# A hybrid attention and mixture-of-experts layer on one core: earlier expert loads, one engine for the remaining parts, picks summed by TensorE

## The chip, the cores and the metric

One core of a Trainium2 chip runs the whole program. The metric is the device time in microseconds (us) of one execution; the median of 3 runs of the kernel before is 2163.66 us (2160.02 to 2170.53). The profile is one execution of its own, with 2164.76 us, of which 2163.0 us lie between the first and the last instruction (the span).

The engines: TensorE (PE; PEld are its weight loads), VectorE (DVE), ScalarE (ACT), GpSimd (POOL) and SyncE (SP, which issues most transfers). Each runs its own instructions in order; between engines, semaphores order the work.

## What is computed

One layer with four parallel token mixers, followed by a mixture of experts and a layer norm. The change touches only the mixture of experts and the norm behind it. Cut to these (16 experts, 2 per token, blocks of 128 tokens, D = 1024, 256 hidden columns per expert):

```python
def expert_block(args):
    x_blk, e = args
    h = jax.nn.silu(x_blk @ w_exp_gate[e]) * (x_blk @ w_exp_up[e])
    return h @ w_exp_down[e]
...
y = zeros((n_tok + 1, dm)).at[slot_tok].add(yb * slot_w[:, None])   # 2 weighed results per token
...
x = layer_norm(DEEPNORM_ALPHA * x + (1.0 + gate_f) * y, ln2_g, ln2_b)
```

## The kernel before, in words

**The blocks.** Tokens are sorted into blocks of 128 for one expert each. With 2048 assignments and 16 experts at most 31 blocks are needed; the loop runs all `NB` = 31. For each block, `block_expert` has the expert, `block_new` whether it differs from the block before, and `block_slot` which of two buffers holds its weights. Blocks that come last and have no tokens repeat the last expert. `blocks()` writes blocks 0 to 3 out, puts 4 to 29 into a hardware loop of two blocks an iteration, and block 30 behind it. The two parities of b have their own buffers (`r`).

**One block.** Gate and up are 128 x 1024 times 1024 x 512. To keep float32 accuracy with float32r matmuls, rows and weights are split into a leading part (`XT_hi`, `e_hi`) and the remaining part (`XT_lo`, `e_lo`), and three products are summed: 24 matmuls in `gate_up` (L1257 to L1259). The work by engine, in the order of its instructions:

- SyncE, `load_weights` (L881): reads three registers, waits until `gate_up(b-2)` is done (`gu_ready`), loads gate and up (1 MB each, L890), waits until `down(b-2)` is done (`down_ready`), loads down (1 MB, L895). The transfers are conditional on `block_new`.
- GpSimd: gathers the rows of block b+1 by index (L1697), then makes the second half of the remaining part of the weights, `rest_of_experts` (L1703).
- TensorE, `pe_block`: transposes the rows of b+1 (`rows_T`, L1240), `gate_up(b)`, `down(b-1)` (8 float32 matmuls, L1275), and `hidden_T(b)` (two transposes, L1265), which waits for the silu of b.
- ScalarE, `act_block`: copies the leading part of the rows of b+1 (L1521) and of its weights in two halves (`leading_experts`, L1528), then the sigmoid of b (L1542), the copy of the transposed hidden rows (L1546), and issues the store of the results of b-1 (L1532).
- VectorE, `dve_block`: the remaining part of the rows of b+1 (L2172), the first half of the remaining part of its weights (`rest_of_experts`, L2176), the two multiplications of the silu of b (L2188, L2192), and the results of b-1 (L2168).

`gate_up` waits for VectorE's half (`w_split`) at its start and for GpSimd's (`w_split_pool`) before its fifth of eight steps.

**The last layer norm.** After the loop GpSimd gathers, for each of 8 groups of 128 tokens, the two results of each token into four buffers (L1722); a buffer is free again when the group two before has been added. ScalarE weighs the first pick (L1559), VectorE adds the weighed second (L2206) and x times alpha (L2212), takes the statistics (L2214, L2215), and with ScalarE's square root (L1569) makes scale and shift (L2217, L2218). ScalarE normalizes (L1571), GpSimd multiplies by the gain (L1735), VectorE adds the bias (L2222), SyncE stores (L905).

Of the kernel before, what the change touches and what calls it, by code (L numbers as in the profile page):

```python
# [7 lines left out]
F32 = mybir.dt.float32  # L8
# [5 lines left out]
P = 128  # L14
# [303 lines left out]
def build(nc, t, out, scratch):  # L318

    ctx = ExitStack()  # L320
    with ctx:
# [3 lines left out]
        def sem(name):  # L325
            return ctx.enter_context(nc.semaphore(name))
# [163 lines left out]
        w_landed = [sem(f"w_landed{i}") for i in range(3)]  # L490
        w_hi, w_split, w_split_pool = sem("w_hi"), sem("w_split"), sem("w_split_pool")
        piece_ready, piece_hi, lo_ready, v_ready = (sem(n) for n in ("piece_ready", "piece_hi", "lo_ready", "v_ready"))
# [43 lines left out]
        pick_in = [sem(f"pick_in{i}") for i in range(4)]  # L536
        y_added = sem("y_added")
        first_weighed = sem("first_weighed")
        ln_var, ln_sd, ln_shift = sem("ln_var"), sem("ln_sd"), sem("ln_shift")
        normed, scaled = sem("normed"), sem("scaled")  # L540
        fin_ready = sem("fin_ready")
# [48 lines left out]

        picks = attn_[:, 0:4, :]
        ln_cols = small[:, 80:80 + 32].rearrange("p (r n) -> p r n", r=4)
# [19 lines left out]
        def expert_half(raw_or_split, half):  # L612
            return raw_or_split[:, 2 * S * half:2 * S * (half + 1)]

        def raw_half(eng, b, half):
# [5 lines left out]
        def refill(b):  # L621

            return not isinstance(b, int) or b >= 2
# [16 lines left out]
        def _(sp):  # L640
# [239 lines left out]

            def load_weights(b, r, least):  # L881
# [4 lines left out]
                slot = sp.value_load(block_slot[0:1, at], min_val=0, max_val=1)  # L886
                if refill(b):
# [11 lines left out]
            blocks(sp, load_weights)  # L899
            sp.wait_ge(gu_ready, NB)  # L900
# [10 lines left out]
        def _(pe):  # L911
# [378 lines left out]
            blocks(pe, pe_block)  # L1290
            down(NB - 1, 0, pe_slot(NB - 1))


        @block.scalar
        def _(act):
# [239 lines left out]
            def act_block(b, r, least):  # L1535
# [11 lines left out]
                if least >= 1:  # L1547
                    store_results(b - 1, 1 - r)

            take_rows(0, 0, 0)  # L1550
            leading_experts(0, 0)
            blocks(act, act_block)
            store_results(NB - 1, 0)
            def weigh_first(j):
                q = 2 * (j % 2)
                act.wait_ge(pick_in[q], 16 * (j // 2 + 1))
                if j >= 4:
                    act.wait_ge(out_done[j % 4], 16 * (j // 4))
                fn(SR[:, j % 4, :], picks[:, q, :], ACT.Copy, scale=topw[:, j:j + 1]).then_inc(first_weighed, 1)  # L1559

            weigh_first(0)
            for turn in range(NT + 1):
                if turn + 1 < NT:
                    weigh_first(turn + 1)
                if turn >= 1:
                    j = turn - 1
                    c = ln_cols[:, j % 4, :]
                    act.wait_ge(ln_var, j + 1)
                    fn(c[:, 2:3], c[:, 1:2], ACT.Sqrt, bias=epsc[:]).then_inc(ln_sd, 1)  # L1569
                    act.wait_ge(ln_shift, j + 1)  # L1570
                    fn(SR[:, j % 4, :], SR[:, j % 4, :], ACT.Identity, scale=c[:, 3:4], bias=c[:, 4:5]).then_inc(normed, 1)  # L1571


        @block.gpsimd
        def _(pool):
# [124 lines left out]

            def rest_of_experts(b, r):
                pool.wait_ge(w_hi, count(b, 2, HI0))
                nc.gpsimd.tensor_tensor(expert_half(e_lo[r], 1), raw_half(pool, b, 1), expert_half(e_hi[r], 1).bitcast(F32),  # L1703
                                        ALU.subtract).then_inc(w_split_pool, 1)
# [12 lines left out]
            def gather_picks(j):  # L1717
                for m in range(2):
                    c = 2 * j + m
                    if m == 0 and j >= 2:  # L1720
                        pool.wait_ge(y_added, j - 1)
                    nc.gpsimd.indirect_dma_start(picks[:, c % 4, :], None, scratch["yb"],  # L1722
                                                 bass.IndirectOffsetOnAxis(ap=dest_idx[:, 8 * m + j:8 * m + j + 1], axis=0)
                                                 ).then_inc(pick_in[c % 4], 16)

            gather_picks(0)
            gather_picks(1)
            pool.wait_ge(rows_in, 96)
            for turn in range(NT + 1):
                if turn + 2 < NT:  # L1730
                    gather_picks(turn + 2)
                if turn >= 1:
                    y = SR[:, (turn - 1) % 4, :]
                    pool.wait_ge(normed, turn)
                    nc.gpsimd.tensor_tensor(y, y, rows[4], ALU.mult).then_inc(scaled, 1)  # L1735


        @block.vector
        def _(dve):
# [439 lines left out]
            dve.wait_ge(x1_out, 16 * NT)  # L2179
            rest_of_rows(0, 0)  # L2180
            rest_of_experts(0, 0)

# [16 lines left out]

            for turn in range(NT + 2):  # L2200
                if turn < NT:
                    y = SR[:, turn % 4, :]
                    q = 2 * (turn % 2) + 1
                    dve.wait_ge(pick_in[q], 16 * (turn // 2 + 1))
                    dve.wait_ge(first_weighed, turn + 1)
                    v.scalar_tensor_tensor(y, picks[:, q, :], topw[:, 8 + turn:9 + turn], y, ALU.mult, ALU.add).then_inc(y_added, 1)  # L2206
                if 1 <= turn <= NT:
                    j = turn - 1
                    y, c = SR[:, j % 4, :], ln_cols[:, j % 4, :]
                    dve.wait_ge(y_added, j + 1)  # L2210
                    dve.wait_ge(xr_in[j % 2], 16 * NT)
                    step(v.scalar_tensor_tensor(y, x1_again[:, j, :], ALPHA, y, ALU.mult, ALU.add))  # L2212
                    for hf in range(2):
                        step(v.bn_stats(stats[:, 0, hf, :], y[:, hf * HALF:(hf + 1) * HALF]))  # L2214
# [4 lines left out]
                if turn >= 2:  # L2219
                    y = SR[:, (turn - 2) % 4, :]  # L2220
                    dve.wait_ge(scaled, turn - 1)
                    v.tensor_tensor(y, y, rows[5], ALU.add).then_inc(fin_ready, 1)  # L2222
# [31 lines left out]
```

## Time and profile before

| what | value |
|---|---|
| median of 3 runs | 2163.66 us |
| the profiled execution | 2164.76 us, span 2163.0 us |
| TensorE busy | 1729.1 us (80% of the span) |
| VectorE busy | 1171.6 us (54%) |
| ScalarE busy | 685.2 us (32%) |
| GpSimd busy | 503.9 us (23%) |
| expert loop, first `gate_up` to the end of the last `down` | about 1608 to 2081 us |
| last layer norm | about 2081 to 2163 us |

The page's shares are means over stages with different limits: attention and the projections take up to about 1580 us, and nothing there is touched. The views read here: the windows (busy time of each engine in a stretch, with granted clock and DMA), the waits (who waited for whom, in total), the chain that ended last in order of time, and the timeline (instructions of one engine with their start, duration and, in square brackets, the idle time before them and what ended it). "issue" is time in which an engine waited for nothing that the profile shows.

### The profile page before, as it was taken

What the parts mean: (1) busy time and instruction counts of PE and PEld (TensorE: products, weight loads), DVE (VectorE), ACT (ScalarE), POOL (GpSimd) and SP (SyncE); (2) the same over time, 40 slices, a digit from 0 to 9 for tenths busy, and PEclk for the clock granted to TensorE, in tenths of its full rate; (3) what the DMA queues carried; (4) which work ended last, traced back from release to release, by engine and by line L of the source; (5) the groups of instructions that cost most, each with busy time, mean ns of one, the idle gap of its engine ahead of it and who ended that gap; (6) DMA issues with size and microseconds to landing.
All of it is one profiled execution on the core that took longest, in us unless ns stands there. A gap on an engine that the chain in (4) does not pass through costs nothing.

```text
span 2163.0 us, 24096 instructions
## 1 busy us (share of the span) xinstructions
PE 1729.1 (80%) x8019; PEld 1313.8 (61%) x8020; DVE 1171.6 (54%) x2043; ACT 685.2 (32%) x1314; POOL 503.9 (23%) x352
## 2 busy tenths in 40 slices
PE   2887699898998866879999999999647667777840
PEld 2566577786877655668888888844235445555520
DVE  5449988989899676361233333244363233333337
ACT  1233234334444454551121211111223233333322
POOL 0001132333333012430000000013123333344425
PEclk9998799999999888999999999999858878878875
DMA  9163566779695632122121212033136736453354
GB/s 296 66 166 70 145 184 181 187 203 224 168 208 153 95 81 71 40 64 71 49 68 49 68 49 68 13 121 130 56 107 205 246 123 208 163 192 126 126 194 155
DMA packets 264842, 280.58 MB, mean 130 GB/s; under 512 B 65448, under 2 KB 216800, under 8 KB 264704
## 3 DMA queue, kind: packets, MB, share of 16 engines
q1 hardware_dynamic: 241232, 220.54, 35.9%
q0 software_dynamic: 10336, 37.55, 5.8%
q10 hardware_dynamic: 13176, 21.21, 3.4%
q8 instruction: 57, 0.93, 0.2%
q14 instruction: 41, 0.34, 0.1%
HBM read 266.27 MB, written 67.77 MB: 154 GB/s over the span
## 4 chain that ended last, share of the span: by engine, by line
PE 55%; DVE 19%; DMA 10%; issue 7%; ACT 5%; SPq 2%; POOL 1%; DVEq 0%; ACTq 0%; POOLq 0%
PE psS L1149 5%; PE psS L1150 5%; PE psS L1151 5%; PE psS L1204 5%; DMA oT<-in_w_exp_up 5%; DVE isel L1834 3%; PE psS L1275 3%; DVE top L1833 3%; PE pb L943 2%; PE pb L944 2%; PE pb L945 2%; PE psT L1091 2%; PE pb L1257 2%; PE pb L1258 2%; DVE isel L1850 2%
## 5 line engine op out<-in xcount | busy, mean ns | idle before, releaser
L1703 POOL TENSOR_TENSOR ring_r<-oT,uT_r 128x2048 fp32r<-128x2048 f32 x31 | 151.9, 4899 | 260.6 <-ACT uT_r L1528 251.6
L1149 PE MATMUL psS<-uhi_r,ring_r 128*128 128x512 f32 x512 | 200.5, 392 | 3.6 <-DVE ring_r L1989 3.6
L1150 PE MATMUL psS<-uT_r,ring_r 128*128 128x512 f32 x512 | 200.2, 391 | 0.0
L1151 PE MATMUL psS<-uhi_r,ring_r 128*128 128x512 f32 x512 | 200.2, 391 | 0.0
L1366 ACT ACTIVATE SR<-SR,negm 128x128 f32<-128x128 f32 (+7 forms) x192 | 108.4, 565 | 273.8 <-DVE negm L1875 271.5
L943 PE MATMUL pb<-uhi_r,ring_r 128*128 128x512 f32 x384 | 164.2, 428 | 11.4 <-DVE ring_r L1776 11.4
L1833 DVE MAX8 top<-isel 128x8 f32<-128x384 f32 (+5 forms) x192 | 170.8, 890 | 2.5
L1834 DVE MATCH_REPLACE8 isel<-top,isel 128x384 f32<-128x384 f32 (+5 forms) x192 | 168.1, 876 | 0.0
L2176 DVE TENSOR_TENSOR ring_r<-oT,uT_r 128x2048 fp32r<-128x2048 f32 x31 | 73.1, 2357 | 165.5 <-ACT uT_r L1528 162.9
L945 PE MATMUL pb<-uhi_r,ring_r 128*128 128x512 f32 x384 | 154.4, 402 | 0.0
L944 PE MATMUL pb<-uT_r,ring_r 128*128 128x512 f32 x384 | 153.9, 401 | 0.0
L1528 ACT ACTIVATE uT_r<-oT 128x2048 fp32r x62 | 115.0, 1904 | 120.5 <-DMA oT<-in_w_exp_up 111.6
L1679 POOL TENSOR_TENSOR uhi<-ring,uhi 128x1024 f32<-128x1024 f32 x8 | 18.7, 2340 | 547.6 <-DVE ring L2032 547.6
L1486 ACT ACTIVATE SR<-psS 128x1024 f32<-128x1024 f32 x32 | 32.9, 1029 | 350.5 <-PE psS L1151 350.5
L1091 PE MATMUL psT<-PT,attn 128*64 128x128 f32 x560 | 100.1, 298 | 25.9 <-ACT oT L1392 14.6
L1257 PE MATMUL pb<-uT_r,attn_r 128*128 128x512 f32 x248 | 111.6, 450 | 3.1 <-DVE ring_r L2176 1.8
L1275 PE MATMUL psS<-isel,nb 128*128 x248 | 111.5, 592 | 0.6 <-issue 0.6
L1149 PEld LDWEIGHTS psS<-uhi_r,ring_r 128*128 128x128 f32 x512 | 96.8, 189 | 24.0 <-issue 3.8
L1150 PEld LDWEIGHTS psS<-uT_r,ring_r 128*128 128x128 f32 x512 | 96.8, 189 | 20.2
L1151 PEld LDWEIGHTS psS<-uhi_r,ring_r 128*128 128x128 f32 x512 | 96.7, 189 | 20.2
L1258 PE MATMUL pb<-ring_r,attn_r 128*128 128x512 f32 x248 | 106.5, 430 | 0.0
L1259 PE MATMUL pb<-uT_r,SR_r 128*128 128x512 f32 x248 | 105.3, 424 | 0.0
(330 smaller groups left out, 3818.0 us busy)
## 6 DMA issues: line engine op xcount, KB each, us to landing
ring<-in_w_in SPq DMA_DIRECT2D x63, 512.0 KB, 3.9
oT<-in_w_exp_gate SPq DMA_DIRECT2D x31, 1024.0 KB
oT<-in_w_exp_up SPq DMA_DIRECT2D x31, 1024.0 KB
isel<-in_w_exp_down SPq DMA_DIRECT2D x31, 1024.0 KB
block_results<-attn ACTq DMA_DIRECT2D x31, 512.0 KB, 3.3
attn_r<-qk_leading SPq DMA_DIRECT2D x52, 256.0 KB, 5.4
attn_r<-qk_remaining SPq DMA_DIRECT2D x51, 256.0 KB, 6.0
qk_leading<-oT_r SPq DMA_DIRECT2D x48, 256.0 KB, 3.0
```

The lines of the kernel that those rows point to most:

```text
L943: mm(o, whi, hi, start=(k == 0), stop=False)
L944: mm(o, whi, lo, start=False, stop=False)
L945: last = mm(o, wlo, hi, start=False, stop=(k == KT - 1))
L1149: mm(o, whi, hi, start=(k == 0), stop=False)
L1150: mm(o, whi, lo, start=False, stop=False)
L1151: last = mm(o, wlo, hi, start=False, stop=(k == KT - 1))
L1257: mm(pb[r][:], hi, whi, start=(k == 0), stop=False)
L1258: mm(pb[r][:], hi, wlo, start=False, stop=False)
L1275: last = mm(psS[r][:, c * HALF:(c + 1) * HALF], HT[:, r, f * P:(f + 1) * P], down_all[:, slot, f * S + c * HALF:f * S + (c + 1) * HALF], s ...
L1703: nc.gpsimd.tensor_tensor(expert_half(e_lo[r], 1), raw_half(pool, b, 1), expert_half(e_hi[r], 1).bitcast(F32), ALU.subtract).then_inc(w_sp ...
L1833: step(v.max(top8[:], acc))
L1834: step(v.match_replace(acc, top8[:], acc, TAKEN))
```

## The change

**Loads.** `load_weights` becomes `load_gate_up` and `load_down`. SyncE now goes, for each block b, through gate and up of b+1 and then down of b. Gate and up of a block no longer wait for `gate_up` of two blocks back, but for the split of its weights (`w_split`, counted twice a block); each of the two functions reads the three registers for itself.

**Split.** GpSimd's half of the remaining part goes to VectorE, behind VectorE's own half and ahead of the silu of the block before; the registers for both halves are read ahead of the first wait. GpSimd only gathers in the loop. For block 0, ScalarE and VectorE split the weights ahead of the rows.

**Picks.** Each of the 16 picks has a buffer of its own (the raw and remaining weights are dead by then); up to four gathers are in flight. VectorE makes, ahead of the rows of block 0, 16 diagonal matrices of the choice weights and one of alpha. After the last `down`, TensorE sums the two picks of a group through the diagonals in PSUM, for the first three groups together with alpha times x. VectorE takes the statistics of these three straight from PSUM; for the other five it adds alpha times x first. The multiplication by the gain moves from GpSimd to VectorE, and ScalarE's weighing is gone.

```diff
-                if refill(b):
-                    sp.wait_ge(gu_ready, b - 1)
+            def load_gate_up(b, r):
+                new, e, slot = load_of(b)
+                if refill(b):
+                    sp.wait_ge(w_split, count(b, 2, SPLIT0 - 4))
...
+            def load_down(b, r):
+                new, e, slot = load_of(b)
                 if refill(b):
                     sp.wait_ge(down_ready, b - 1)
...
+            def load_block(b, r, least):
+                if least < NB - 1:
+                    load_gate_up(b + 1, 1 - r)
+                load_down(b, r)
+
+            load_gate_up(0, 0)
+            blocks(sp, load_block)
...
-                pe.wait_ge(w_split, b + 1 + SPLIT0)
+                pe.wait_ge(w_split, count(b, 2, SPLIT0 - 1))
...
-                        pe.wait_ge(w_split_pool, b + 1)
+                        pe.wait_ge(w_split, count(b, 2, SPLIT0))
...
+            def add_picks(j):
+                for m in range(2):
+                    c = 2 * j + m
+                    pe.wait_ge(pick_in[c % 4], 16 * (c // 4 + 1))
+                    for hf in range(2):
+                        last = mm(pick_sum(j)[:, hf * HALF:(hf + 1) * HALF], choice_diag[m][:, j * P:(j + 1) * P],
+                                  picks[c][:, hf * HALF:(hf + 1) * HALF], start=(j >= N_SUMMED and m == 0), stop=(m == 1))
+                last.then_inc(picks_summed, 1)
...
-            def pool_block(b, r, least):
-                if least < NB - 1:
-                    gather_rows(b + 1, 1 - r, least + 1)
-                rest_of_experts(b, r)
-
-            gather_rows(0, 0, 0)
-            blocks(pool, pool_block)
+            blocks(pool, gather_rows)
...
+            for c in range(2 * NT):
+                j, m = c // 2, c % 2
+                if c >= 4:
+                    pool.wait_ge(pick_in[c % 4], 16 * (c // 4))
+                nc.gpsimd.indirect_dma_start(picks[c], None, scratch["yb"],
...
             def rest_of_experts(b, r):
+                first, third = raw_half(dve, b, 0), raw_half(dve, b, 1)
                 dve.wait_ge(w_hi, count(b, 2, HI0 - 1))
-                v.tensor_tensor(expert_half(e_lo[r], 0), raw_half(dve, b, 0), expert_half(e_hi[r], 0).bitcast(F32), ALU.subtract
+                v.tensor_tensor(expert_half(e_lo[r], 0), first, expert_half(e_hi[r], 0).bitcast(F32), ALU.subtract
                                 ).then_inc(w_split, 1)
+                dve.wait_ge(w_hi, count(b, 2, HI0))
+                v.tensor_tensor(expert_half(e_lo[r], 1), third, expert_half(e_hi[r], 1).bitcast(F32),
+                                ALU.subtract).then_inc(w_split, 1)
...
+            for turn in range(NT + 1):
+                y = SR[:, (turn - 1) % 4, :]
                 if turn < NT:
+                    j, c = turn, ln_cols[:, turn % 4, :]
+                    dve.wait_ge(picks_summed, j + 1)
+                    if j < N_SUMMED:
+                        full = pick_sum(j)
+                    else:
+                        full = SR[:, j % 4, :]
+                        if j >= 4:
+                            dve.wait_ge(out_done[j % 4], 16 * (j // 4))
+                        v.scalar_tensor_tensor(full, x1_again[:, j, :], ALPHA, pick_sum(j), ALU.mult, ALU.add
+                                               ).then_inc(x1_added, 1)
+                        dve.wait_ge(x1_added, j + 1 - N_SUMMED)
                     for hf in range(2):
+                        step(v.bn_stats(stats[:, 0, hf, :], full[:, hf * HALF:(hf + 1) * HALF]))
                     v.bn_aggr(c[:, 0:2], stats[:, 0, :, :].rearrange("p a b -> p (a b)")).then_inc(ln_var, 1)
+                if turn >= 1:
+                    dve.wait_ge(normed, turn)
+                    step(v.tensor_tensor(y, y, rows[4], ALU.mult))
+                if turn < NT:
                     dve.wait_ge(ln_sd, j + 1)
...
```

## Rows read from the trace of the kernel before

**Rows 1.** Windows, the expert loop: length, busy time by engine, PEclk, DMA share, GB/s.
```profile
1608.00:2081.00 473.00, 355.39 (x1286) 245.77 (x1286) 168.12 (x154) 162.56 (x152) 185.89 (x89) 0.84 0.50 170
```

**Rows 2.** Waits in the loop: who waited for whom, us in total, times, longest.
```profile
PE pb L1265 <- DVE attn L2192: 92.5, 17, 13.0
ACT uT_r L1528 <- DMA oT<-in_w_exp_up: 111.6, 13, 14.0
```

**Rows 3.** Chain in order of time, one load: start, us, what.
```profile
1680.38 0.38 SPq L895
...
1683.47 0.39 SPq L890
...
1694.93 1.92 ACT uT_r L1528
```

**Rows 4.** Windows of 2 us, columns as in rows 1.
```profile
1684.00:1686.00 2.00, 2.00 (x11) 1.65 (x10) 0.55 (x1) 0.00 (x0) 0.00 (x0) 1.00 1.03 403
...
1694.00:1696.00 2.00, 0.00 (x0) 0.00 (x0) 0.00 (x0) 1.07 (x1) 0.00 (x0) 0.50 1.01 398
```

**Rows 5.** Timeline of TensorE: start, us, line, operands, count, idle before and releaser.
```profile
1666.46 0.69 PE L1265 MATMUL pb<-ident_sb,attn 128*128 128x128 f32 x2 [10.00 <-DVE attn L2192]
1668.45 1.97 PE L1240 MATMUL psT<-ident_sb,attn 128*128 128x128 f32 x8 [1.31 <-issue]
...
2030.41 0.38 PE L1265 MATMUL pb<-ident_sb,attn 128*128 128x128 f32 x2
...
2036.98 3.59 PE L1275 MATMUL psS<-isel,nb 128*128 x8
2041.32 0.44 PE L1265 MATMUL pb<-ident_sb,attn 128*128 128x128 f32 x2 [0.75 <-DVE attn L2192]
2043.44 1.27 PE L1240 MATMUL psT<-ident_sb,attn 128*128 128x128 f32 x8 [1.68 <-issue]
...
2054.89 0.38 PE L1265 MATMUL pb<-ident_sb,attn 128*128 128x128 f32 x2
```

**Rows 6.** Timeline of ScalarE and of VectorE in the same iteration.
```profile
2035.41 3.71 ACT L1528 ACTIVATE uT_r<-oT 128x2048 fp32r x2 [1.77 <-issue]
...
2045.67 3.71 ACT L1528 ACTIVATE uT_r<-oT 128x2048 fp32r x2
...
2038.18 2.29 DVE L2176 TENSOR_TENSOR ring_r<-oT,uT_r 128x2048 fp32r<-128x2048 f32 x1 [3.28 <-ACT uT_r L1528]
2040.39 0.41 DVE L2188 TENSOR_TENSOR attn<-pb,attn 128x256 f32<-128x256 f32 x1
```

**Rows 7.** Timeline of SyncE's issues ahead of block 4.
```profile
1631.99 0.38 SPq L895 DMA_DIRECT2D isel<-in_w_exp_down  x1
...
1649.24 0.39 SPq L890 DMA_DIRECT2D oT<-in_w_exp_gate  x1
```

**Rows 8.** Groups by line, VectorE before the loop: count, busy us, mean ns.
```profile
L2148 DVE TENSOR_SCALAR SR<-SR,PT 128x128 f32<-128x128 f32 x16 | 4.5, 278 | 0.0
```

**Rows 9.** Timeline of the last layer norm.
```profile
2095.55 1.28 DVE L2206 SCALAR_TENSOR_TENSOR SR<-attn,PT,SR 128x1024 f32<-128x1024 f32 x1 [13.83 <-DMA attn<-block_results,dest_idx]
...
2119.40 3.17 POOL L1735 TENSOR_TENSOR SR<-SR,uhi 128x1024 f32<-128x1024 f32 x1 [1.36 <-ACT SR L1571]
2120.29 3.36 DVE L2212 SCALAR_TENSOR_TENSOR SR<-uT,SR 128x1024 f32<-128x1024 f32 x1
...
2123.69 1.42 DVE L2214 BATCH_NORM_STATS2 stats<-SR 128x6 f32<-128x512 f32 x2
...
2128.37 3.36 DVE L2212 SCALAR_TENSOR_TENSOR SR<-uT,SR 128x1024 f32<-128x1024 f32 x1
...
2151.26 1.22 DVE L2212 SCALAR_TENSOR_TENSOR SR<-uT,SR 128x1024 f32<-128x1024 f32 x1
...
2158.62 1.22 DVE L2222 TENSOR_TENSOR SR<-SR,uhi 128x1024 f32<-128x1024 f32 x1 [2.59 <-POOL SR L1735]
```

**Rows 10.** DMA issues by line: us to landing, the picks.
```profile
attn<-block_results,dest_idx POOLq DMA_INDIRECT x16, 5.6
```

More of the change, by code:

```diff
@@ L588, in stand, with pick_sum, normed_from @@
             eng.wait_ge(phase, 5 * n)
-        picks = attn_[:, 0:4, :]
+        picks = [oT_[:, c // 2, c % 2, :] for c in range(8)] + [ring_[:, c, :] for c in range(8)]
+        choice_diag = [uhi_[:, 5 + m, :] for m in range(2)]
+        alpha_ident = PT[:, 0, HALF:HALF + P]
+        N_SUMMED = 3
+        def pick_sum(j):
+            return psT[:] if j % 3 == 2 else psS[j % 3][:]
+        def normed_from(j):
+            return pick_sum(j) if j < N_SUMMED else SR[:, j % 4, :]
         ln_cols = small[:, 80:80 + 32].rearrange("p (r n) -> p r n", r=4)
@@ L879, in _, with load_of @@
             sp.wait_ge(experts_ready, 1)
-            def load_weights(b, r, least):
+            def load_of(b):
                 at = bass.ds(b, 1)
@@ L886, in load_weights @@
                 slot = sp.value_load(block_slot[0:1, at], min_val=0, max_val=1)
+                return new, e, slot
+            def load_gate_up(b, r):
+                new, e, slot = load_of(b)
                 if refill(b):
-                    sp.wait_ge(gu_ready, b - 1)
+                    sp.wait_ge(w_split, count(b, 2, SPLIT0 - 4))
                 for c0, name in ((0, "w_exp_gate"), (FF, "w_exp_up")):
@@ L897, in load_weights @@
                              cond=new).then_inc(down_in[r], 16)
-            blocks(sp, load_weights)
+            def load_block(b, r, least):
[4 more added lines that the diff above has]
+            blocks(sp, load_block)
             sp.wait_ge(gu_ready, NB)
@@ L1291, in _, with add_x1 @@
             down(NB - 1, 0, pe_slot(NB - 1))
+            pe.wait_ge(diag_ready, 1)
+            pe.wait_ge(yb_ready, NB)
+            def add_x1(j):
+                if j == 0:
+                    for i in range(2):
+                        pe.wait_ge(xr_in[i], 16 * NT)
+                for hf in range(2):
+                    mm(pick_sum(j)[:, hf * HALF:(hf + 1) * HALF], alpha_ident, x1_again[:, j, hf * HALF:(hf + 1) * HALF],
+                       start=True, stop=False)
+            def add_picks(j):
+                for m in range(2):
+                    c = 2 * j + m
+                    pe.wait_ge(pick_in[c % 4], 16 * (c // 4 + 1))
+                    for hf in range(2):
+                        last = mm(pick_sum(j)[:, hf * HALF:(hf + 1) * HALF], choice_diag[m][:, j * P:(j + 1) * P],
+                                  picks[c][:, hf * HALF:(hf + 1) * HALF], start=(j >= N_SUMMED and m == 0), stop=(m == 1))
+                last.then_inc(picks_summed, 1)
+            for j in range(N_SUMMED):
+                add_x1(j)
+            for j in range(NT):
+                if 3 <= j < 3 + N_SUMMED:
+                    pe.wait_ge(normed, j - 2)
+                elif j >= 3:
+                    pe.wait_ge(x1_added, j - 2 - N_SUMMED)
+                add_picks(j)
         @block.scalar
@@ L1548, in act_block @@
                     store_results(b - 1, 1 - r)
+            leading_experts(0, 0)
             take_rows(0, 0, 0)
-            leading_experts(0, 0)
             blocks(act, act_block)
             store_results(NB - 1, 0)
[L1554 to L1571, printed above, removed]
+            fn(sd[:, 0:1], epsc[:], ACT.Sqrt)
+            for j in range(NT):
+                c = ln_cols[:, j % 4, :]
+                act.wait_ge(ln_var, j + 1)
+                fn(c[:, 2:3], c[:, 1:2], ACT.Sqrt, bias=epsc[:]).then_inc(ln_sd, 1)
+                act.wait_ge(ln_shift, j + 1)
+                fn(SR[:, j % 4, :], normed_from(j), ACT.Identity, scale=c[:, 3:4], bias=c[:, 4:5]).then_inc(normed, 1)
         @block.gpsimd
@@ L1699, in gather_rows @@
                                              ).then_inc(xg_in[r], 16)
[L1701 to L1704, printed above, removed]
-            def pool_block(b, r, least):
-                if least < NB - 1:
-                    gather_rows(b + 1, 1 - r, least + 1)
-                rest_of_experts(b, r)
-            gather_rows(0, 0, 0)
-            blocks(pool, pool_block)
+            blocks(pool, gather_rows)
             pool.wait_ge(yb_out[0], 16 * (NB // 2 + 1))
             pool.wait_ge(yb_out[1], 16 * (NB // 2))
[L1717 to L1727, printed above, removed]
-            pool.wait_ge(rows_in, 96)
[L1729 to L1735, printed above, removed]
+            pool.wait_ge(rows_in, 96)
+            for c in range(2 * NT):
[3 more added lines that the diff above has]
+                nc.gpsimd.indirect_dma_start(picks[c], None, scratch["yb"],
+                                             bass.IndirectOffsetOnAxis(ap=dest_idx[:, 8 * m + j:8 * m + j + 1], axis=0)
+                                             ).then_inc(pick_in[c % 4], 16)
         @block.vector
@@ L2174, in rest_of_experts @@
             def rest_of_experts(b, r):
+                first, third = raw_half(dve, b, 0), raw_half(dve, b, 1)
                 dve.wait_ge(w_hi, count(b, 2, HI0 - 1))
-                v.tensor_tensor(expert_half(e_lo[r], 0), raw_half(dve, b, 0), expert_half(e_hi[r], 0).bitcast(F32), ALU.subtract
+                v.tensor_tensor(expert_half(e_lo[r], 0), first, expert_half(e_hi[r], 0).bitcast(F32), ALU.subtract
                                 ).then_inc(w_split, 1)
+                dve.wait_ge(w_hi, count(b, 2, HI0))
+                v.tensor_tensor(expert_half(e_lo[r], 1), third, expert_half(e_hi[r], 1).bitcast(F32),
+                                ALU.subtract).then_inc(w_split, 1)
             dve.wait_ge(x1_out, 16 * NT)
+            rest_of_experts(0, 0)
+            dve.wait_ge(pool_out, 16 * (NT + 1))
+            v.tensor_scalar(alpha_ident, ident[:], ALPHA, None, ALU.mult)
+            for m in range(2):
+                for j in range(NT):
+                    last = v.tensor_scalar(choice_diag[m][:, j * P:(j + 1) * P], ident[:], topw[:, 8 * m + j:8 * m + j + 1],
+                                           None, ALU.mult)
+            last.then_inc(diag_ready, 1)
             rest_of_rows(0, 0)
-            rest_of_experts(0, 0)
             def dve_block(b, r, least):
@@ L2218, in _ @@
                     v.scalar_tensor_tensor(c[:, 4:5], c[:, 0:1], -1.0, c[:, 3:4], ALU.mult, ALU.mult).then_inc(ln_shift, 1)
-                if turn >= 2:
-                    y = SR[:, (turn - 2) % 4, :]
-                    dve.wait_ge(scaled, turn - 1)
+                if turn >= 1:
                     v.tensor_tensor(y, y, rows[5], ALU.add).then_inc(fin_ready, 1)
```

26 lines of the change are left out of this document (9 added, 17 removed).

## The prediction

> **What bounds the kernel now.** I read the page's chain first: its last 560 us alternate between TensorE and transfers of `w_exp_up`, and after 2081 us no matmul is left in it. So two stages count, the expert loop (31 blocks) and the last layer norm. In the loop TensorE, the busiest engine, works 355 of 473 us [rows 1]. The view of waits says where the rest goes: 92.5 us of TensorE's idle time, in 17 waits, lie before `hidden_T` (L1265) and end with VectorE's second multiplication, L2192 [rows 2]. VectorE is late because `dve_block(b)` puts the split of block b+1 ahead of the silu of block b, and that split waits for the weights of b+1: ScalarE, which makes its leading half, waits 111.6 us, in 13 waits, for the transfer [rows 2].
>
> The chain in order of time shows why a transfer is late [rows 3]. SyncE issues the down load at 1680.38 (it had waited for the `down` of two blocks back), reads its three registers again and issues gate at 1683.47, 3.1 us later; ScalarE starts on the weights at 1694.93, 11.5 us after the gate issue. So gate and up stand behind the wait of the down load ahead of them, and one block's matmuls are all that covers them.
>
> **Loads asked for earlier.** Before, gate and up of b+3 go out after `down(b)`; now gate and up of b+2 go out after the down load of b, which waits for `down(b-2)`: that is one block earlier by order. Their own wait changes from `gate_up` done to the split of two blocks back, which ends no later than that point by more than a microsecond or two. Queued behind this wait on SyncE is only the next down load, needed more than a block later. SyncE reads registers twice a block instead of once: 2 x 3.1 = 6.2 us, under the 12 of a block. Does a load then arrive in time? From `down(b-2)` to the point where ScalarE has taken the rows of b+2 is one block (13.1, below) and 3 us of transposes and copy, 16; less 3.1 for SyncE leaves 13, and a load takes 11.5 [rows 3]. Bandwidth: a block with a new expert moves 3 x 1.05 MB of weights and 2 x 0.52 of rows and results, 4.2 MB; at the 403 GB/s of a full stretch [rows 4] 10.4 us. So the loads leave the path, with 1.5 us of room, least where several experts of one block follow each other.
>
> **What is late next** is the loop without loads, which the trace shows at its end, where the last blocks repeat one expert [rows 5]. From `hidden_T` at 2030.41 to the next at 2041.32 are 10.91 us (0.75 of it waiting); then 2.12 to the row transposes at 2043.44 (1.68 of it the loop's edge, reported as issue); then 11.45 to `hidden_T` at 2054.89. An iteration of two blocks is 24.5 us. Before, 12 iterations from 1668.45 to 2043.44 take 31.25 each.
>
> **VectorE alone splits.** This puts a second split of 2.29 us [rows 6] on VectorE ahead of the silu, and takes its counterpart off GpSimd, on which no wait of TensorE ends. Odd half: ScalarE's first half ends at 2045.67 + 1.9 = 2047.6, two splits end at 2052.2, two multiplications of 0.42 at 2053.2, and TensorE comes only at 2054.89: nothing. Even half: ScalarE's first half ends at 2037.3. The register reads now stand ahead of the wait, so I let the first split start at 2037.4 instead of 2038.18; the second ends at 2042.0, where the silu started at 2040.39: +1.6, all of it on TensorE, which waited there already. If the reads are no earlier it is +2.3; if the edge of 1.68 overlaps it, 0. I take the worked case, 1.7 with semaphores: 26.2 us an iteration. Twelve are 314.4 instead of 375.0: **-60.6**.
>
> **Entry and end of the loop.** TensorE waits 10.00 us before `hidden_T` at 1666.46 [rows 5], for block 4. Its gate load went out at 1649.24; now at `down(0)`, 1631.99, + 3.1 = 1635.1 [rows 7]. 14 us earlier covers that wait; block 2's earlier load gives a little more, the second split takes as much: **-10**. From block 28 on, +2 for the last second splits. Ahead of block 0 stand 17 small multiplications for the diagonals, 0.28 us each [rows 8] = 4.8, but the split of block 0 moves ahead of its rows: +1, with -2 and +4 as ends. The loop in all: -60.6 - 10 + 2 + 1 = **-68**.
>
> **The last layer norm.** A turn on VectorE is 8.08 us (L2212 at 2120.29 and 2128.37) [rows 9]: two weighings (1.28 and 3.36), statistics 1.42 + 0.21, two small ones of 0.16, addition 1.22, gaps. The 3.36 stands beside GpSimd's multiplication of 3.17 at 2119.40; alone the same operation takes 1.22 (2151.26). After: TensorE weighs the picks, and GpSimd's multiplication comes to VectorE at 1.22 (the price of L2222). A turn with j >= 3: 1.22 + 1.42 + 0.21 + 1.22 + 0.32 + 1.22 + about 0.4 of gaps = 6.0; turns 1 and 2 read the sum from PSUM and skip one operation, 4.7; turn 0 about 2.6; the last two operations 2.6. Together 2.6 + 9.4 + 30 + 2.6 = 44.6. TensorE per turn: 4 float32 matmuls of 0.45 (8 take 3.59) [rows 5], 0.9 at half clock, 3.6 us at most, beside VectorE; the six for x1 fall into the wait for the first picks. These are there at 2095.55; two matmuls more make 2097.5. 2097.5 + 44.6 = 2142.1, where the last addition ends now at 2159.84: **-17.7**. The trace of before has no statistics read from PSUM: between 0 and 0.1 more for each of 22 reads, 2 us; I take 0: the operation at 2040.39 [rows 6] reads PSUM and takes 0.41 for 256 elements, a third of the 1.22 for 1024 out of SBUF. Picks: four in flight at 5.6 us [rows 10], and the issues between them, make about 28 us for 16, under 44.6.
>
> **Sum.** 2164.76 (the profiled execution; its span is 2163.0) - 68 - 17.7 = 2079; the median of the runs shown is 1.1 lower. I say 2080.
>
> **TensorE's clock.** The granted clock was 0.50 (1.2 GHz) from 1694 to 1696 us, after TensorE had stood idle, and 1.00 (2.4 GHz) in the busy stretch from 1684 [rows 4]. I keep the mix of the unloaded iteration, as the wait and the edge in it stay. The Trainium skill (TensorE: Matmul & The Clock Gate, Part 1) says that the clock follows how busy the engine has lately been. The rows agree; by that rule a loop with fewer waits might keep the upper level, and the sum would be that of rival (a).
>
> **Rivals.** (a) The clock stays up, or the second split is hidden by the edge. For it: TensorE's idle time shrinks from 118 to about 60 us. Against: the unloaded iteration has its waits too. Price: about 2 us an iteration, 13 x 2 = 26: 2054. 13%.
> (b) Loads still partly seen. For it: room of only 1.5 us, and stretches of new experts that ask for 8.4 MB an iteration. Against: those are few, and repeated experts between them let the loads catch up. If each of the 13 loads now waited for still comes 2.2 us late, +28: 2108. 20%.
> (c) The tail keeps its 8 us a turn, because picks or the exchange between VectorE and ScalarE set it: 2097. 6%.
> (d) Slower: loads are no earlier, since SyncE still stands at the down load's wait, and VectorE's second split comes in series behind every late load. It decides from the point at which the weights of b+1 land after `gate_up(b)` ends. Price: 17 waits x 2.35 = +40, less 17.7: 2187. That is also the case in which the change does not do what it says. 4%.
> The forecast itself, with its bounds (2062 to 2098): 57%.
>
> **Range and chances.** With (a), (b) and (c) the range is 2054 to 2112. Of this kernel about 0.5%, 11 us, can be told from no change: faster 0.94, same 0.02, slower 0.04.
>
> **What would show it.** In the changed profile: ScalarE's wait for `w_exp_up` under 20 us instead of 111.6; L1265's successor waiting 2 to 3 us in even blocks and not at all in odd ones; iterations with and without loads equal, near 26; L2212's successor at 1.22; turns of 6.0. Wrong would be: waits for the transfer still above 50 us, iterations near 30, or a second split that TensorE does not feel.

## The result, and the profile after

The changed kernel takes 2046.03 us (median of 4 runs, 2044.50 to 2050.08), the kernel before on the same chip 2165.89 us (2160.02 to 2170.53): a ratio of 0.9451 [0.9422, 0.9480], 120 us less. That is 34 us under the forecast of 2080 and 8 us under the lower end of its range. The sign was right; the size was not.

Where did it go? The profiled execution has a span of 2042.7 us. Two views split the difference of 120.3 us from 2163.0. The last results of the expert loop (the addition before the last layer norm, now L2193) start at 1979.12 us, against 2080.50 before: the loop gives 101.4, where 68 were forecast. From there to the end of the span it is 63.6 instead of 82.5 us: 18.9, where 17.7 were forecast. So the miss lies in the loop.

The windows view of the loop after, columns as in [rows 1]; below it two of the 2 us windows of [rows 4], by their times:

```profile
1608.00:1979.00 371.00, 324.68 (x1285) 219.51 (x1283) 230.75 (x182) 165.50 (x153) 32.01 (x55) 0.98 0.63 211
...
1684.00:1686.00 2.00, 2.00 (x9) 1.50 (x8) 1.97 (x1) 2.00 (x2) 0.00 (x0) 1.00 1.09 393
1694.00:1696.00 2.00, 2.00 (x11) 1.64 (x10) 0.48 (x1) 1.60 (x1) 0.26 (x1) 1.00 0.96 350
```

TensorE's idle time in the loop falls from 118 to 46 us, and its own busy time from 355.39 to 324.68 at about the same number of instructions: the same matmuls take 31 us less. The granted clock says why: 0.98 on the mean of the loop instead of 0.84 [rows 1]. The second of the short windows, in which TensorE stood at 0.50 before [rows 4], is now full at 1.00. The sum of my forecast had only a part of that: it took over the clock of the one unloaded iteration, and left a clock that stays up to rival (a).

The view of waits in the loop after (who waited for whom: us in total, times, longest); the first two answer to [rows 2], the third is the gap ahead of the row transposes:

```profile
PE pb L1294 <- DVE attn L2228: 8.8, 16, 2.2
...
ACT uT_r L1586 <- DMA oT<-in_w_exp_up: 3.2, 3, 1.5
...
PE psT L1269 <- issue: 35.6, 28, 1.7
```

TensorE's wait for the silu is down from 92.5 to 8.8 us, ScalarE's wait for the transfer from 111.6 to 3.2: the loads have left the path. The gap reported as issue is larger than before (20.8 us there); that is where most of the second split will be found.

SyncE's issues after, from the timeline (start, duration, line, operands), answer to [rows 3] and [rows 7]; the last line is ScalarE's copy of what is asked for at 1730.53:

```profile
1726.92 0.39 SPq L918 DMA_DIRECT2D isel<-in_w_exp_down  x1
1730.53 0.39 SPq L910 DMA_DIRECT2D oT<-in_w_exp_gate  x1
1731.13 0.56 SPq L910 DMA_DIRECT2D oT<-in_w_exp_up  x1
1738.84 0.09 SPq L918 DMA_DIRECT2D isel<-in_w_exp_down  x1
...
1742.59 3.72 ACT L1586 ACTIVATE uT_r<-oT 128x2048 fp32r x2
```

Gate still follows the down load by 3.6 us, but it is now the gate of the block after: ScalarE starts to split what is asked for at 1730.53 12.1 us later, without waiting for it, where the load of [rows 3] needed 11.5.

The last layer norm after, from the timeline of VectorE and of the engines that feed it, answers to [rows 9]:

```profile
1979.12 1.22 DVE L2193 TENSOR_TENSOR attn<-psS,uhi 128x1024 f32<-128x1024 f32 x1 [3.31 <-PE psS L1304]
...
1987.05 5.57 PE L1330 MATMUL psS<-uT,PT 128*128 128x512 f32 x8 [7.97 <-DMA uT<-x_rows]
1987.18 0.94 POOL L1758 DMA_INDIRECT oT<-block_results,dest_idx  x1 [53.21 <-DMA block_results<-attn]
...
1994.04 0.94 POOL L1758 DMA_INDIRECT oT<-block_results,dest_idx  x1 [0.92 <-DMA oT<-block_results,dest_idx]
...
1994.17 6.17 PE L1338 MATMUL psS<-oT,uhi 128*128 128x512 f32 x14
...
1997.81 1.43 DVE L2251 BATCH_NORM_STATS2 stats<-psS 128x6 f32<-128x512 f32 x2 [17.46 <-PE psS L1338]
...
2015.09 1.21 DVE L2247 SCALAR_TENSOR_TENSOR SR<-uT,psS 128x1024 f32<-128x1024 f32 x1
...
2016.34 1.42 DVE L2251 BATCH_NORM_STATS2 stats<-SR 128x6 f32<-128x512 f32 x2
...
2020.54 1.21 DVE L2247 SCALAR_TENSOR_TENSOR SR<-uT,psT 128x1024 f32<-128x1024 f32 x1
...
2038.38 1.23 DVE L2261 TENSOR_TENSOR SR<-SR,uhi 128x1024 f32<-128x1024 f32 x1
```

A turn is 5.45 us (2015.09 to 2020.54) instead of 8.08; the operation that took 3.36 beside GpSimd's multiplication takes 1.21 [rows 9]. Statistics cost 1.43 read from PSUM and 1.42 read from SBUF: the price of zero that I took holds.

### The profile page after: what moved, and what is told of

The parts are those of the page before. It is cut to its first block, busy times and chain, and to the rows that moved or that the text cites. A ratio compares the mean times of both kernels' runs of the same rounds, so it can differ in the third digit from the quotient of the medians.

```text
span 2042.7 us, 24613 instructions
## 1 busy us (share of the span) xinstructions
PE 1731.6 (85%) x8095; PEld 1301.4 (64%) x8096; DVE 1227.5 (60%) x2088; ACT 678.7 (33%) x1307; POOL 325.3 (16%) x312
## 4 chain that ended last, share of the span: by engine, by line
PE 58%; DVE 21%; issue 7%; DMA 6%; ACT 4%; SPq 2%; ACTq 1%; POOL 1%; DVEq 0%; POOLq 0%
PE psS L1178 6%; PE psS L1179 6%; PE psS L1180 6%; PE psS L1233 5%; DVE isel L1859 3%; DVE top L1858 3%; PE psS L1304 3%; PE pb L972 3%; PE pb L973 3%; PE pb L974 3%; PE psT L1120 2%; PE pb L1120 2%; DVE isel L1875 2%; PE psT L1103 2%; DMA oT<-in_w_exp_up 2%
## 5 line engine op out<-in xcount | busy, mean ns | idle before, releaser
L1726 POOL TENSOR_TENSOR uhi<-ring,uhi 128x1024 f32<-128x1024 f32 x8 | 18.7, 2340 | 547.9 <-DVE ring L2057 547.9
L980 PE MATMUL pb<-ring_r,uhi_r 128*128 128x256 f32 (+1 forms) x320 | 96.6, 302 | 9.2 <-DVE oT_r L1811 5.5
L1286 PE MATMUL pb<-uT_r,attn_r 128*128 128x512 f32 x248 | 101.9, 411 | 1.2 <-ACT nb L1604 1.2
L1233 PE MATMUL psS<-oT,attn 128*128 128x512 f32 x224 | 98.6, 593 | 2.9 <-DVEq L587 2.9
L1287 PE MATMUL pb<-ring_r,attn_r 128*128 128x512 f32 x248 | 98.5, 397 | 0.0
L1288 PE MATMUL pb<-uT_r,SR_r 128*128 128x512 f32 x248 | 98.3, 397 | 0.0
```

What stands on the lines that cost most here:

```text
L1233: last = mm(psS[j % 2][:, hf * HALF:(hf + 1) * HALF], mrg[k][:, j * P:(j + 1) * P], wo[:, k, hf * HALF:(hf + 1) * HALF], start=(i == 0), s ...
```

## The experiments

**The yardstick.** The forecast counted 12 iterations of the hardware loop, from the row transposes at 1668.45 to those at 2043.44 [rows 5]: 31.25 us each. The transposes of the same two blocks (5 and 29, those near 1600 us being of block 0) give the length of an iteration in every trace. For the kernel after they stand here, from TensorE's timeline; (1942.53 - 1654.34) / 12 = 24.02:

```profile
1654.34 1.09 PE L1269 MATMUL psT<-ident_sb,attn 128*128 128x128 f32 x8 [1.55 <-issue]
...
1942.53 1.09 PE L1269 MATMUL psT<-ident_sb,attn 128*128 128x128 f32 x8 [1.43 <-issue]
```

All eight experiments at a glance (medians of 4 runs; ratio to the runs of before on the same chip, with its interval; the granted clock is the mean over the same twelve iterations):

| kernel | us | ratio | an iteration | granted clock |
|---|---|---|---|---|
| before | 2164 to 2166 | 1 | 31.25 | 0.83 |
| after | 2046.0 | 0.9451 [0.9422, 0.9480] | 24.02 | 0.99 |
| loads_only | 2041.2 | 0.9437 [0.9419, 0.9455] | 22.08 | 0.99 |
| split_only | 2182.2 | 1.0079 [1.0061, 1.0097] | 32.77 | 0.84 |
| picks_only | 2143.6 | 0.9920 [0.9889, 0.9951] | 31.45 | 0.83 |
| loads_picks | 2020.1 | 0.9324 [0.9293, 0.9355] | 22.20 | 0.99 |
| order_only | 2077.7 | 0.9601 [0.9573, 0.9630] | 26.01 | 0.93 |
| before_noload | 2036.7 | 0.9426 [0.9379, 0.9472] | 22.06 | 1.00 |
| after_noload | 2035.8 | 0.9418 [0.9390, 0.9445] | 23.22 | 1.00 |
| second_twice | 2111.8 | 0.9775 [0.9741, 0.9808] | 28.56 | 0.91 |

**The parts by themselves.** The theory that the two traces give, T1: the loads are off the path, and with the waits gone TensorE's clock stays at its upper level; the second split on VectorE is a cost. The rival, T2: the split itself, or a silent GpSimd, brings part of the gain. Three kernels make one part of the change alone.

The new load order alone, GpSimd keeping its half of the split:

```
-            blocks(sp, load_weights)
+            load_gate_up(0, 0)
+            blocks(sp, load_block)
...
-                    sp.wait_ge(gu_ready, b - 1)
+                    sp.wait_ge(w_split, b - 1 + SPLIT0)
+                    sp.wait_ge(w_split_pool, b - 1)
```

> Only the loads change (order and the wait for the split of two blocks back); GpSimd keeps its half of the split, the last layer norm is as before. Theory 1 (my forecast missed TensorE's clock): the loads leave the path, TensorE hardly waits, the clock stays at the upper level, and the second split on VectorE is a small cost of about 1 us an iteration that is absent here; loop 105 to 115 us shorter than before, 2050 to 2060 us, iterations of 22.5 us. Theory 2 (the split is the source of the surplus, because GpSimd no longer works beside VectorE): iterations stay at the 24.5 us of the unloaded iteration of before, loop 85 us shorter, about 2080 us.

It took 2041.2 us, 123 less than before and 9 better than T1's range. This one part makes the whole gain, without VectorE's split and without the new tail. The twelve iterations of before and of this kernel, columns as in [rows 1]:

```profile
1668.45:2043.44 374.99, 277.33 (x1008) 192.74 (x1009) 131.47 (x120) 129.51 (x120) 144.64 (x73) 0.83 0.51 171
```

```profile
1654.87:1919.78 264.91, 246.91 (x1008) 170.56 (x1009) 131.33 (x120) 130.76 (x120) 144.90 (x73) 0.99 0.72 246
```

Of the 110 us between them 80 are idle time of TensorE and 30 its own busy time for the same 1008 matmuls, at 0.99 instead of 0.83.

VectorE alone splits, on the old loads and the old tail:

```
-                pool.wait_ge(w_hi, count(b, 2, HI0))
-                nc.gpsimd.tensor_tensor(expert_half(e_lo[r], 1), raw_half(pool, b, 1), expert_half(e_hi[r], 1).bitcast(F32),
-                                        ALU.subtract).then_inc(w_split_pool, 1)
...
+                dve.wait_ge(w_hi, count(b, 2, HI0))
+                v.tensor_tensor(expert_half(e_lo[r], 1), third, expert_half(e_hi[r], 1).bitcast(F32),
+                                ALU.subtract).then_inc(w_split, 1)
```

> Only the split moves to VectorE; loads and last layer norm as before. Theory 1: behind each late load VectorE now makes two splits before the silu, so each of the 13 to 17 late blocks costs 1.5 to 2.3 us more: 2185 to 2205 us, slower than before. Theory 2: with GpSimd silent the loop is faster, 2150 us or less.

It is 18 us slower (2182.2), just under T1's range, and T2 falls. The wait that bounds the loop grows from 92.5 us in 17 [rows 2] to 115.2 in 18, from the view of waits of this kernel:

```profile
PE pb L1265 <- DVE attn L2185: 115.2, 18, 14.9
```

A wait is 6.4 us on the mean instead of 5.4: each late load is followed by the longer split.

The new tail alone:

```
-            gather_picks(0)
-            gather_picks(1)
...
-                fn(SR[:, j % 4, :], picks[:, q, :], ACT.Copy, scale=topw[:, j:j + 1]).then_inc(first_weighed, 1)
...
+                        last = mm(pick_sum(j)[:, hf * HALF:(hf + 1) * HALF], choice_diag[m][:, j * P:(j + 1) * P],
+                                  picks[c][:, hf * HALF:(hf + 1) * HALF], start=(j >= N_SUMMED and m == 0), stop=(m == 1))
```

> Loads and split as before; only the last layer norm changes (picks in 16 buffers, TensorE sums them, GpSimd's multiplication on VectorE). The traces give 82.5 us from the last results to the end before and 63.6 after, so theory 1 expects 18.9 us less, 2147 us. A rival: the end is faster in the changed kernel only because the loop left TensorE's clock up; then about 2155.

2143.6: 20.6 less, near the 17.7 of the forecast. From the last results to the end of the span it is 63.6 us (2077.36 to 2141.0), as in the changed kernel, though the loop ahead of it keeps its 0.83: the rival, that the end is faster only through the loop's clock, falls.

**Two parts without the third.** The changed kernel with the second half of the split given back to GpSimd:

```
-            blocks(pool, gather_rows)
+            def rest_of_experts(b, r):
+                pool.wait_ge(w_hi, count(b, 2, HI0))
...
-                    sp.wait_ge(w_split, count(b, 2, SPLIT0 - 4))
+                    sp.wait_ge(w_split, b - 1 + SPLIT0)
+                    sp.wait_ge(w_split_pool, b - 1)
```

> The changed kernel with the second half of the split given back to GpSimd. Theory 1: the second split on VectorE costs about 1 us an iteration, so 10 to 15 us less than the changed kernel, 2031 to 2036 us. Theory 2: the split was the gain, so 2060 us or more.

2020.1 us: 11 better than T1's range, 144 under before and 26 under the changed kernel (24 when each is taken against before on its own chip; the two intervals of the table do not touch). It is the best version that was run. Its four runs lie between 2013.72 and 2028.30, and the profiled one is the slowest of them. An iteration falls from 24.02 to 22.20: the second split costs 1.82 us an iteration. From the groups by line, with the idle time before them at the end of a line, first of this kernel, then of the one after:

```profile
L1270 PE MATMUL psT<-ident_sb,attn 128*128 128x128 f32 x248 | 36.7, 295 | 32.8 <-issue 19.0 <-DVE SR_r L2209 7.3 <-DMA attn<-moe_rows,slot_now 6.4
...
L1295 PE MATMUL pb<-ident_sb,attn 128*128 128x128 f32 x62 | 12.2, 278 | 4.0 <-DVE attn L2236 3.9
```

```profile
L1269 PE MATMUL psT<-ident_sb,attn 128*128 128x128 f32 x241 | 35.6, 294 | 41.0 <-issue 35.6 <-DVE SR_r L2197 5.3
L1294 PE MATMUL pb<-ident_sb,attn 128*128 128x128 f32 x62 | 13.2, 295 | 8.8 <-DVE attn L2228 8.8
```

The second split shows mostly as the gap reported as issue ahead of the row transposes, 16.6 us longer (35.6 against 19.0); the wait for the silu is only 4.9 longer (8.8 against 3.9).

**What the order and what the earlier release bring.** The new loads differ in two ways: gate and up of the next block ahead of down, and a wait for the splits instead of for `gate_up`. The second alone undone, on the changed kernel:

```
                 if refill(b):
-                    sp.wait_ge(w_split, count(b, 2, SPLIT0 - 4))
+                    sp.wait_ge(gu_ready, b - 1)
```

> The changed kernel, with the gate and up load of block b waiting for gate_up of block b-2 again (as before the change) instead of for the splits of block b-2; gate and up are still asked for ahead of down. In the trace after the change a gate load is issued at 1730.53 us, 4.8 us before the gate_up that it would now wait for ends (1735.3), and the copy that reads it starts at 1743: a load has 12.5 us and takes about 11.5. T1 (both parts of the new load order are needed): each of about 13 loads lands some 4 us late, ScalarE waits for DMA 30 to 55 us in all, and 2075 to 2100 us. T2 (the order on the queue is all, the earlier release of the raw weights is worth nothing): 2041 to 2051 us.

2077.7 us, as T1 has it: the earlier release brings the last 32 us. The order brings most, some 84 us by an estimate: split_only less the 20.6 of the tail would be 2161.6 with the old loads. The view of waits, then one load in the timelines of ScalarE and of TensorE behind it:

```profile
PE pb L1294 <- DVE attn L2228: 29.5, 16, 3.9
ACT uT_r L1586 <- DMA oT<-in_w_exp_up: 29.1, 11, 3.7
```

```profile
1681.84 3.71 ACT L1586 ACTIVATE uT_r<-oT 128x2048 fp32r x2 [3.47 <-DMA oT<-in_w_exp_up]
...
1689.25 0.69 PE L1294 MATMUL pb<-ident_sb,attn 128*128 128x128 f32 x2 [3.92 <-DVE attn L2228]
```

The load comes 3.47 us late, and TensorE waits 3.92. ScalarE has eleven such waits, 29 us in all (T1 had 30 to 55). Where a load has 12.1 us and needs 11.5, a release some 4.5 us earlier decides (1730.53, where the last matmul of the `gate_up` that it waits for here ends at 1735.02 in the changed kernel).

**The iteration without loads.** The forecast rested on one unloaded iteration at the end of the trace of before, 24.5 us [rows 5]. Is that what an iteration costs, or was it still disturbed? The same edit on the kernel before and on the kernel after leaves out every load of expert weights behind the first block's:

```
-            step(v.tensor_copy(block_new[:], blk_new))
+            step(v.memset(block_new[:], 0))
...
-            step(v.tensor_copy(block_slot[:], blk_new))
-            step(v.tensor_scalar(block_slot[:], block_slot[:], 1, None, ALU.bitwise_and))
+            step(v.memset(block_slot[:], 0))
```

> The kernel before without any load of expert weights after the first block's (left out; every block uses the first expert's weights), GpSimd still doing its half of the split. T1 (an iteration without waits for loads keeps TensorE at its upper clock: the unloaded iteration of 24.5 us in the trace before was itself slowed by the wait just before it): gate_up 5.7 us in nearly every block, iterations of 21.5 to 22 us, 2035 to 2050 us in all. T3 (the iteration itself costs 24.5 us, and what the new kernel gains comes from something else in its order): 2075 to 2090 us with gate_up at 7 us in every second block.

> The changed kernel without any load of expert weights after the first block's (left out; every block uses the first expert's weights). T1 (the loads are wholly hidden and cost nothing else): 2038 to 2047 us. T3 (transfers still slow the other engines or the gathers): under 2030 us.

before_noload takes 2036.7 us, T1's value, with iterations of 22.06 where I had 24.5. Windows over the two `gate_up` of one iteration, first near the end of the kernel before (the iteration of [rows 5]), then of before_noload:

```profile
2044.40:2051.60 7.20, 7.20 (x27) 5.82 (x26) 3.52 (x2) 4.63 (x3) 2.98 (x4) 0.78 0.22 88
2055.90:2061.60 5.70, 5.70 (x28) 4.73 (x27) 1.75 (x2) 3.42 (x3) 0.00 (x0) 1.00 0.24 93
```

```profile
1840.40:1846.10 5.70, 5.70 (x26) 4.51 (x25) 1.47 (x3) 3.81 (x3) 1.50 (x3) 1.00 0.52 184
1852.40:1858.10 5.70, 5.70 (x25) 4.51 (x25) 3.20 (x2) 4.77 (x4) 1.71 (x4) 1.00 0.38 128
```

In the iteration that I took for unloaded the granted clock was 0.78 over one of the two `gate_up`, 7.2 us instead of 5.7, and there was a wait of 0.75 before it and slower transposes after it (1.27 against 1.04). 1.5 + 0.75 + 0.2 is the 2.45 between 24.5 and 22.06. In the twelve iterations of before_noload neither appears: TensorE never waits for the silu, and the granted clock is 1.00.

Why that one iteration still has the wait of 0.75, some 30 us behind the last late load, isn't settled. ScalarE's copy starts 1.77 us after it has taken the rows [rows 6], in before_noload 0.98 (below), and VectorE and TensorE follow it; what holds ScalarE up there no run shows.

```profile
1843.32 3.71 ACT L1528 ACTIVATE uT_r<-oT 128x2048 fp32r x2 [0.98 <-DMA oT<-in_w_exp_up]
```

after_noload takes 2035.8 us, 10 less than after: between T1 and T3. The loads still cost 24.02 - 23.22 = 0.8 us an iteration, some 10 us in all, not the 28 of rival (b). With GpSimd's help they cost nothing: loads_only has 22.08 at 246 GB/s, before_noload 22.06 at 95. Against before_noload it is 23.22 - 22.06 = 1.16 longer an iteration: the second split with nothing else in play in the loop. Of the 13.9 us in twelve iterations 11.3 are idle time of TensorE, none of it a wait for VectorE. Where that goes, from the timelines of VectorE and TensorE, first before_noload, then after_noload:

```profile
1836.91 0.42 DVE L2191 TENSOR_TENSOR attn<-pb,attn 128x256 f32<-128x256 f32 x1
...
1839.10 0.38 PE L1265 MATMUL pb<-ident_sb,attn 128*128 128x128 f32 x2
...
1839.32 1.04 PE L1240 MATMUL psT<-ident_sb,attn 128*128 128x128 f32 x8
```

```profile
1846.47 0.42 DVE L2227 TENSOR_TENSOR attn<-pb,attn 128x256 f32<-128x256 f32 x1
...
1847.24 0.38 PE L1294 MATMUL pb<-ident_sb,attn 128*128 128x128 f32 x2
...
1848.55 1.09 PE L1269 MATMUL psT<-ident_sb,attn 128*128 128x128 f32 x8 [0.92 <-issue]
```

With GpSimd's help VectorE is done 1.8 us before TensorE comes to `hidden_T` (1837.33 to 1839.10), and the next transposes follow at once. With the second split it is done 0.35 us before (1846.89 to 1847.24), TensorE does not wait for it, and yet 0.92 us open up behind `hidden_T`. Between the two stand only TensorE's register reads for the next block (`pe_slot`); that they can run ahead while the matmuls before are still working, and only if `hidden_T`'s wait is over by then, fits the rows but was not tried by itself.

**The split's price doubled.** The changed kernel with VectorE's second subtraction done twice in every block:

```
+                v.tensor_tensor(expert_half(e_lo[r], 1), third, expert_half(e_hi[r], 1).bitcast(F32),
+                                ALU.subtract).then_inc(twice, 1)
+                dve.wait_ge(twice, b + 1)
                 v.tensor_tensor(expert_half(e_lo[r], 1), third, expert_half(e_hi[r], 1).bitcast(F32),
                                 ALU.subtract).then_inc(w_split, 1)
```

> The changed kernel with VectorE's split of the second half done twice in every block, 2.3 us more of VectorE in each of 31 blocks. T1 (VectorE's split ends last before gate_up in every block, so all of it is on the path): +60 to +75 us, 2105 to 2120 us, with a wait of TensorE for VectorE of 2 to 3 us in each block; if waits of that size let TensorE's clock fall, gate_up goes back to over 7 us in part of the blocks and it is over 2130 us. T2 (the split has room, as the forecast's half on the path): +25 to +40 us.

2111.8 us, 66 more, in T1's range. An iteration is 4.54 us longer, where two more splits are 2 x 2.29 = 4.58, and TensorE waits for VectorE in 22 of the 24 blocks of the twelve iterations: VectorE has no room left. The timeline of TensorE over two blocks:

```profile
1713.93 0.44 PE L1294 MATMUL pb<-ident_sb,attn 128*128 128x128 f32 x2 [1.25 <-DVE attn L2231]
...
1716.07 1.09 PE L1269 MATMUL psT<-ident_sb,attn 128*128 128x128 f32 x8 [1.70 <-issue]
...
1728.53 0.69 PE L1294 MATMUL pb<-ident_sb,attn 128*128 128x128 f32 x2 [2.46 <-DVE attn L2231]
...
1730.16 1.97 PE L1269 MATMUL psT<-ident_sb,attn 128*128 128x128 f32 x8 [0.94 <-issue]
```

Behind the wait of 2.46 us the transposes take 1.97 instead of 1.09, at a granted clock of 0.50: the lower level is back, with no load late. The twelve iterations after, and here:

```profile
1654.34:1942.53 288.19, 251.80 (x1009) 170.48 (x1009) 183.82 (x144) 131.51 (x120) 27.60 (x48) 0.99 0.67 224
```

```profile
1657.69:2000.39 342.70, 275.75 (x1008) 187.88 (x1009) 237.78 (x168) 131.01 (x120) 27.62 (x48) 0.91 0.55 189
```

Of the 54.5 us between them 30.6 are idle time of TensorE and 24.0 slower matmuls. So T1's waits of 2 to 3 us in each block did not come (they are 1.5 on the mean there): the slower matmuls seem to fill part of what would be waiting, which wasn't tried by itself. Nor did its other case, over 2130 us with the lower clock.

## Why the prediction was right or wrong

**What bounds the kernel, and the loads asked for earlier: right.** The loads left the path as worked out (13 us for 11.5; measured 12.1), and rival (b) did not come. One piece of the working was wrong without harm to the sum: I put the whole gain on the order, and of the new wait I asked only that it end no more than a microsecond or two later than the old one; it ends some 4.5 us earlier, and order_only shows 32 us for that.

**What is late next: wrong, and this is the step that failed.** "An iteration of two blocks is 24.5 us" was read from one iteration behind the last load, and "I keep the mix of the unloaded iteration" carried its clock into all the others. That iteration was not undisturbed: one of its two `gate_up` ran at 0.78, behind a wait. What made that wait is open, but an iteration in which no load keeps TensorE waiting is 22.06 us (before_noload) or 22.08 (loads_only, 0.2 us of waiting in all twelve). Over 12 iterations that makes 29 us. The loop was missed by 33: these 29, less 3 for the second split and what the loads still cost (1.96 us an iteration over 22.06, where I had 1.7), and 7 from its entry and ends, below.

**VectorE alone splits: near in size, wrong in place.** I priced it at 1.7 us an iteration; it costs 1.82 (24.02 against 22.20), 1.16 without loads. But I had all of it in the even half, as a wait of 2 to 3 us, and nothing in the odd half. Without loads it is the other way round: against before_noload the odd half is 0.90 us longer, as a gap behind `hidden_T`, the even half 0.26, and TensorE waits for VectorE in neither. With loads the halves are 0.71 and 1.10 longer than in loads_picks, and the 16 waits of the changed kernel are 0.55 us on the mean. With the path so different, that the size came out near is in part luck. Twelve iterations of 24.02 instead of 26.2 make 86.8 instead of 60.6.

**Entry and end of the loop:** the entry, from the transposes of block 0 to those of block 5, takes 56.3 us (1598.09 to 1654.34) instead of 68.3 (1600.16 to 1668.45): 12.0 less, where I had 10. The end is 0.5 shorter instead of 2 longer, the head 2.1 shorter (1598.09 against 1600.16) instead of 1 longer, which says little: in the ten traces the transposes of block 0 start between 1592.80 and 1605.14. With the -86.8 this is the -101.4.

**The last layer norm: right,** -18.9 against -17.7. First statistics 18.7 us after the last results (1979.12 to 1997.81), forecast 17.0; VectorE's part 41.8 us (to 2039.61), forecast 44.6: two misses that partly cancel. The matmuls for x1 fall into the wait for the first pick, as said: its arrival releases GpSimd at 1994.04, and the first sum starts at 1994.17, right behind them.

**The clock.** The mean granted clock of the loop is 0.98 against 0.84, and second_twice brings slow stretches back by waits for VectorE alone. The Trainium skill (TensorE: Matmul & The Clock Gate, Part 1) says that the clock follows how busy the engine has lately been; both agree. Rival (a) had 13%, and its first case, that the clock stays up, is the one that came (2054 us; measured 2046). It was under-priced, 2 us an iteration instead of 2.45, since the wait of 0.75 goes with the slow stretch. My ground against it was that the unloaded iteration has its waits too; in before_noload the gap of the loop's edge stays, 1.62 us, but the wait does not, and the clock holds.

## What to carry to other kernels

An iteration at the end of a loop is no sample of the undisturbed loop while its clock and its waits still show a disturbance: look at the granted clock of each stretch, and price the matmuls at the level that they would have without the waits that the change removes. Work taken off a slow engine that nobody waits for is no gain: GpSimd's half of the split, 4.9 us long, ended in time, and the same half on VectorE cost 26 us. And a second engine can cost time where the first "does not wait" for it: with VectorE's slack down from 1.8 to 0.35 us, 0.92 us came out on TensorE as a gap.

## What was not expected of the hardware

The clock held over a whole iteration of before_noload with a gap of 1.62 us in it (ahead of the transposes at 1851.28), from its windows:

```profile
1839.00:1861.00 22.00, 20.38 (x85) 14.05 (x84) 11.05 (x10) 10.79 (x10) 12.05 (x7) 1.00 0.27 95
```

In the kernel before, a wait of 0.75 with a gap of 1.68 behind it was followed by a `gate_up` at 0.78 [rows 5]. In split_only a wait of 0.80, with a gap of 1.16 behind it, was followed by transposes of 1.09 us and a `gate_up` at 1.00:

```profile
2015.65 0.44 PE L1265 MATMUL pb<-ident_sb,attn 128*128 128x128 f32 x2 [0.80 <-DVE attn L2185]
...
2017.24 1.09 PE L1240 MATMUL psT<-ident_sb,attn 128*128 128x128 f32 x8 [1.16 <-issue]
```

So no single wait of this size settles what the next block is granted; what does stays open here.

GpSimd's subtraction of 128 x 2048 takes 4.9 us in loads_picks, against VectorE's 2.29 for the same size, and VectorE's operations of 0.42 that run beside it are no longer than in the changed kernel, where GpSimd is silent. In the last layer norm of before an operation of VectorE took 3.36 us beside GpSimd's multiplication. In both rows of 3.36 that [rows 9] shows it starts 0.89 us after the multiplication begins (2119.40, and 2127.48 below) and ends 1.08 us after the multiplication ends. But the row that I called alone, 1.22 us at 2151.26, has a multiplication beside it too; there VectorE began first:

```profile
2127.48 3.17 POOL L1735 TENSOR_TENSOR SR<-SR,uhi 128x1024 f32<-128x1024 f32 x1 [1.72 <-ACT SR L1571]
...
2151.56 3.12 POOL L1735 TENSOR_TENSOR SR<-SR,uhi 128x1024 f32<-128x1024 f32 x1 [4.85 <-ACT SR L1571]
```

So for this operation it seems to matter which of the two begins first; the operations of 0.42 us begin inside GpSimd's subtraction and are not slowed. Which operations disturb each other wasn't tried.
